# A two-layer encoder trunk: up projections with weights stationary, inverse root in the residual, biases masked ahead

## The chip, the core and the metric

The kernel runs on one core of a Trainium2 chip. The metric is the device time of one execution in microseconds (us), the median of three runs. PE is TensorE, PEld its weight loads, DVE VectorE, ACT ScalarE, POOL GpSimd; SP issues most DMAs.

## The reference, cut to what matters

```python
def rmsnorm(x, g):
    y = xf * lax.rsqrt(jnp.mean(xf * xf, axis=-1, keepdims=True) + EPS)
    return (y * g.astype(jnp.float32)).astype(x.dtype)
def swiglu(h, w1, w3, w2):
    return (jax.nn.silu(h @ w1) * (h @ w3)) @ w2
...
    for l in range(DEPTH):
        x = x + 0.5 * swiglu(rmsnorm(x, g_ff1[l]), w1_ff1[l], w3_ff1[l], w2_ff1[l])
        ...
        x = x + merged @ w_o[l]
        x = x + 0.5 * swiglu(rmsnorm(x, g_ff2[l]), w1_ff2[l], w3_ff2[l], w2_ff2[l])
    return rmsnorm(x, g_final)
```

x is 256 x 1024, D_FF is 2816, DEPTH 2. Branch b of three adds a relative bias to scores of a window on a 64-wide grid; outside the window nothing may be attended to.

## The kernel before

All matmuls run in fp32r on operands split in two parts. A weight unit is 1 MB (128 x 2048), loaded by SP into one of three slots of `raw`; ACT copies it to `whi` (`to_hi`, L396) and DVE subtracts for `wlo` (`to_lo`, L964). A product is three matmuls (`three`, L598 to L600): high by high, high by low, low by high. The x tiles are transposed and split into `xTh` and `xTl`, without the inverse root of the mean square (`rstd`), which is multiplied in behind the product. A layer is FFN 1 (33 units), QKV (18), the mixing stage (gates, branches and W_o) and FFN 2 (33).

An FFN runs over 11 chunks of 256 hidden columns. A chunk has two up units (`up`; the first 512 of x's features, then the last) that hold 256 columns of w1 beside 256 of w3, and one down unit. Up keeps a 128 x 128 block of x stationary and moves 512 weight columns, 24 matmuls a unit (`unit_rows`), into banks 4 and 5 (banks 6 and 7 for chunk 1). ACT takes silu of the w1 half (`gates_silu`, L434), DVE multiplies the w3 half, `rstd` and it into `h` (`gated_h`, L1007); PE transposes `h` with four 128 x 128 transposes (`turn_h`, L695), ACT and DVE split the result into `hTh` and `hTl` (L426, L1001), and `down` of the chunk before moves 512 columns of w2, 24 matmuls, into banks 0 to 3. PE's order in a chunk is up, `turn_h` of the chunk before, up, down of the chunk before; in the last chunk `turn_h` of the last chunk stands in the middle of that down. Chunks 2 to 9 are a hardware loop. Each engine has its program in order by hand, with semaphores.

The QKV stage already has units the other way round (`unit_columns`): weights stationary, x moving 256 wide, 48 matmuls a unit; its row of `rstd` along the free dimension comes from ones times a diagonal (L805). In the mixing stage each step has a unit of gates or of a branch, the scores of one pair of heads, transposes of probabilities (L851), and values. The biases of pairs 4 to 7 are loaded by SP as windows of `rpb` (L265), POOL adds the mask (L373, 128 x 1024 elements, once per pair and layer), and DVE adds the result to the scores (`add_bias`, L1160).

## Time and profile before

| | |
|---|---|
| median of 3 runs | 1299.23 us (1298.26 to 1299.87) |
| profiled execution | 1298.48 us, its span 1296.5 us |
| PE busy | 1282.9 us (99%) |
| weight loads busy | 1083.4 us (84%) |
| DVE, ACT, POOL busy | 789.7, 622.2, 40.5 us |
| granted TensorE clock, mean | 0.998 of full |

The span is the profiled execution from its first to its last record. Matmuls are pipelined: a row's own length (0.39 us for 512 columns) is longer than the distance to the next row's start, and it is the distance that a matmul costs PE.

### The profile page before, as it was taken

The page shows a single profiled execution, that of the slowest core. Times are in us where ns is not written, and L with a number is a line of the kernel's source. Part 1 is how long each engine was busy: PE and PEld are TensorE (multiplying, and loading weights), DVE is VectorE, ACT ScalarE, POOL GpSimd, SP SyncE. Part 2 cuts the span into 40 slices and gives each one's busy share as a digit, 9 for nine tenths or more (in the row PEclk, how much of TensorE's full clock was granted, in tenths as well). Part 3 has the DMA queues.
Part 4 walks back from the last instruction along what each step waited for, and adds up shares of the span by engine and source line. Part 5 has one row for each costly group of instructions (what it writes and reads, how often), then busy time and mean ns, then how long its engine had stood idle before and what let it go on. Part 6 is the DMA issues. An engine that isn't in the chain of part 4 may idle for free.

```text
span 1296.5 us, 16746 instructions
## 1 busy us (share of the span) xinstructions
PE 1282.9 (99%) x6707; PEld 1083.4 (84%) x6707; DVE 789.7 (61%) x1015; ACT 622.2 (48%) x749; POOL 40.5 (3%) x53
## 2 busy tenths in 40 slices
PE   8999999999999999999999999999999999999998
PEld 6888889998788888888888888899987888888886
DVE  6455546446997864555475445655479887655444
ACT  6434444435766454344454443443377554534443
POOL 0200000000200000000000000000003000000000
PEclk9999999999999999999999999999999999999999
DMA  8555545564845445555455555465557445555551
GB/s 288 209 178 188 192 166 192 195 216 140 218 126 179 166 182 198 179 184 192 167 190 195 193 179 181 160 210 192 183 186 208 127 163 195 186 187 194 191 178 52
DMA packets 57051, 236.74 MB, mean 183 GB/s; under 512 B 21104, under 2 KB 27504, under 8 KB 30248
## 3 DMA queue, kind: packets, MB, share of 16 engines
q1 hardware_dynamic: 55856, 234.44, 52.7%
q10 hardware_dynamic: 1112, 1.57, 0.4%
q8 instruction: 36, 0.59, 0.2%
q14 instruction: 15, 0.12, 0.0%
q0 software_dynamic: 32, 0.02, 0.0%
HBM read 234.94 MB, written 1.07 MB: 182 GB/s over the span
## 4 chain that ended last, share of the span: by engine, by line
PE 92%; DVE 5%; issue 1%; ACT 1%; DMA 0%; POOL 0%; POOLq 0%; ACTq 0%; DVEq 0%
PE bank L598 29%; PE bank L600 29%; PE bank L599 29%; DVE wlo L964 1%; PE bank L695 1%; DVE probs L1233 1%; PE bank L667 1%; PE bank L851 1%; DVE pTl L1187 1%; PE bank L865 1%; DMA params<-in_params 0%; DVE hTl_last L1085 0%; DVE hTl L1190 0%; DVE sneg L1160 0%; ACT whi L396 0%
## 5 line engine op out<-in xcount | busy, mean ns | idle before, releaser
L964 DVE TENSOR_TENSOR wlo<-raw,whi 128x2048 fp32r<-128x2048 f32 x209 | 478.5, 2291 | 295.3 <-ACT whi L396 295.1
L396 ACT ACTIVATE whi<-raw 128x2048 fp32r<-128x2048 f32 x209 | 398.9, 1910 | 259.8 <-PE bank L600 257.8
L598 PE MATMUL bank<-whi,xTh 128*128 128x512 f32 x1072 | 424.8, 396 | 0.0
L600 PE MATMUL bank<-whi,xTl 128*128 128x512 f32 x1072 | 418.3, 390 | 0.0
L599 PE MATMUL bank<-wlo,xTh 128*128 128x512 f32 x1072 | 417.6, 390 | 0.0
L600 PEld LDWEIGHTS bank<-whi,xTl 128*128 128x128 f32 x1072 | 201.2, 188 | 43.0
L598 PEld LDWEIGHTS bank<-whi,xTh 128*128 128x128 f32 x1072 | 201.4, 188 | 40.4 <-issue 0.9
L599 PEld LDWEIGHTS bank<-wlo,xTh 128*128 128x128 f32 x1072 | 201.6, 188 | 39.6
L598 PE MATMUL bank<-whi,hTh 128*128 128x512 f32 x320 | 124.9, 390 | 0.0
L600 PE MATMUL bank<-whi,hTl 128*128 128x512 f32 x320 | 124.6, 389 | 0.0
L599 PE MATMUL bank<-wlo,hTh 128*128 128x512 f32 x320 | 124.5, 389 | 0.0
L598 PE MATMUL bank<-xTh,whi 128*128 128x256 f32 x384 | 108.8, 283 | 0.0
L600 PE MATMUL bank<-xTh,wlo 128*128 128x256 f32 x384 | 108.7, 283 | 0.0
L599 PE MATMUL bank<-xTl,whi 128*128 128x256 f32 x384 | 108.7, 283 | 0.0
L426 ACT ACTIVATE hTh<-bank 128x512 fp32r<-128x512 f32 x40 | 23.9, 598 | 154.1 <-PE bank L695 154.1
L434 ACT ACTIVATE silu<-bank,rstd 128x256 f32<-128x256 f32 x88 | 41.7, 474 | 110.3 <-PE bank L600 110.3
L1001 DVE TENSOR_TENSOR hTl<-bank,hTh 128x512 fp32r<-128x512 f32 x40 | 27.7, 692 | 85.1 <-ACT hTh L426 85.1
L599 PEld LDWEIGHTS bank<-xTl,whi 128*128 128x128 f32 x384 | 73.7, 192 | 0.2
L598 PEld LDWEIGHTS bank<-xTh,whi 128*128 128x128 f32 x384 | 73.7, 192 | 0.2
L600 PEld LDWEIGHTS bank<-xTh,wlo 128*128 128x128 f32 x384 | 73.7, 192 | 0.0
L600 PEld LDWEIGHTS bank<-whi,hTl 128*128 128x128 f32 x320 | 60.1, 188 | 12.5
L599 PEld LDWEIGHTS bank<-wlo,hTh 128*128 128x128 f32 x320 | 60.1, 188 | 12.4
(144 smaller groups left out, 1128.2 us busy)
## 6 DMA issues: line engine op xcount, KB each, us to landing
raw<-in_stream SPq DMA_DIRECT2D x209, 1024.0 KB, 4.7
bias<-t_rows SPq DMA_DIRECT2D x24, 256.0 KB, 6.5
bias<-in_rpb SPq DMA_DIRECT2D x16, 256.0 KB, 5.9
raw<-in_stream SPq DMA_DIRECT2D x11, 256.0 KB, 7.0
x<-in_x SPq DMA_DIRECT2D x4, 256.0 KB, 5.8
gate<-in_g_final ACTq DMA_DIRECT2D x1, 512.0 KB, 3.7
out_y<-nat SPq DMA_DIRECT2D x1, 512.0 KB, 2.7
raw<-in_stream ACTq DMA_DIRECT2D x1, 256.0 KB, 3.8
```

The costliest lines, as they stand in the source:

```text
L396: act.activation(whi[:, s, :], raw[:, s, :], ACT.Copy).then_inc(hi_ready, 1)
L426: act.activation((hTh_last if last else hTh)[:, :, :], bank[turned][:, :].rearrange("p (a b) -> p a b", a=2), ACT.Copy).then_inc(h_hi, 1)
L434: act.activation(silu[:, t, :], bank[ab + t][:, 0:FC], ACT.Silu, scale=rstd[:, 0, t:t + 1]).then_inc(silu_done, 1)
L598: pe.matmul(dst, sh, mh, start=start, stop=False)
L599: pe.matmul(dst, sh, ml, start=False, stop=False)
L600: return pe.matmul(dst, sl, mh, start=False, stop=stop)
L667: last = pe.transpose(bank[6 + q % 2][:, k * P:(k + 1) * P], src[:, t, c:c + P], ident[:, :])
L695: last = pe.transpose(bank[turned][:, j * S + t * P:j * S + (t + 1) * P], h[:, t, j * P:(j + 1) * P], ident[:, :])
L851: last = pe.transpose(bank[4 + m][:, kb * S + t * P:kb * S + (t + 1) * P], probs[:, m, t, kb * P:(kb + 1) * P], ident[:, :])
L865: last = pe.matmul(bank[6][:, t * P:(t + 1) * P], pTa[:, kb, t * P:(t + 1) * P], v[:, b, kb, blk * P:(blk + 1) * P], start=kb == 0, stop=k ...
L964: dve.tensor_tensor(wlo[:, s, :], raw[:, s, :], whi[:, s, :].bitcast(F32), ALU.subtract).then_inc(unit_split, 1)
L1001: dve.tensor_tensor(lo[:, :, :], bank[turned][:, :].rearrange("p (a b) -> p a b", a=2), hi[:, :, :].bitcast(F32), ALU.subtract).then_inc(h ...
```

## The change

From chunk 1 on, an up unit keeps 128 x 128 blocks of the weights stationary and moves x: `whi` moves the high and low parts of x side by side (512 columns, hence the new tile `xT`), `wlo` the high part (256). Four banks (4 to 7) hold four blocks of 128 hidden columns; the left half holds products of the high part, the right those of the low. ACT copies the right halves to SBUF (`copy_halves`), DVE adds the left ones (`sum_halves`), multiplies the w1 blocks by a row of `rstd` (`ff_row`, made once per FFN by two matmuls), ACT takes silu, DVE multiplies (`gate_later`). The result lies transposed already, so `turn_h` is left for chunk 0 alone. The w3 half gets no `rstd`; the residual multiplies by `rstd[:, 1]`, which is half of it, instead of by 0.5. Chunk 0 keeps its form and moves to banks 0 and 1. The eight masked biases are made in FFN 1 of layer 0, one per chunk: SP loads, POOL masks, SP stores to `masked` in DRAM; the mixing stages load the finished ones.

```diff
+MASK_AT = [6 + 3 * j for j in range(DEPTH * BLK + 1)]
...
-        xTh = sb("xTh", [P, KC, S], F32R)
-        xTl = sb("xTl", [P, KC, S], F32R)
+        xT = sb("xT", [P, KC, 2, S], F32R)
+        xTh, xTl = xT[:, :, 0, :], xT[:, :, 1, :]
...
+        ff_row, ff_diag, ff_ones = o[:, 0, 0:S], o[:, 0, S:2 * S], o[:, 1, 0:P]
...
+        masked = nc.dram_tensor("masked", [DEPTH * BLK, P, 2 * TILES * S], F32, kind="Internal").ap()
...
+            def load_unmasked(j):
+                l, blk, ring = j // BLK, j % BLK, j % 2
+                if j >= 2:
+                    sp.wait_ge(masked_stored, 16 * (j - 1))
...
+            def store_masked(j):
+                sp.wait_ge(bias_masked, j + 1)
+                sp.dma_start(masked[j, :, :], bias[:, j % 2, :, :, :].rearrange("p m t k -> p (m t k)")).then_inc(masked_stored, 16)
...
+                    sp.dma_start(bias[:, ring, :, :, :].rearrange("p m t k -> p (m t k)"), masked[l * BLK + blk, :, :]).then_inc(bias_landed[ring], 16)
                     return
...
+                    if l == 0 and u in MASK_AT:
+                        j = MASK_AT.index(u)
+                        if j >= 1:
+                            store_masked(j - 1)
+                        if j < DEPTH * BLK:
+                            load_unmasked(j)
                 sp.wait_ge(t5_stored, 16)
+                sp.wait_ge(masked_stored, 16 * DEPTH * BLK)
...
                 if l:
                     inverse_rms(l, 0)
+                if l == 0:
+                    pool.wait_ge(mask_landed, 16)
+                    for j in range(DEPTH * BLK):
+                        pool.wait_ge(bias_landed[j % 2], 32 * (j // 2 + 1))
...
+                        pool.tensor_tensor(tiles, tiles, every, ALU.add).then_inc(bias_masked, 1)
                 inverse_rms(l, 1)
...
-                for s in range(4 * BB, 4 * BB + 4):
-                    pool.wait_ge(bias_landed[s % 2], n_bias(l, s))
...
-                    pool.tensor_tensor(tiles, tiles, every, ALU.add).then_inc(bias_masked, 1)
...
+                pool.memset(ff_ones, 1.0).then_inc(ff_ones_set, 1)
...
-            def h_to_hi(l, f, c, last=False, turned=6):
-                act.wait_ge(h_turned, n_chunk(l, f, c))
-                act.activation((hTh_last if last else hTh)[:, :, :], bank[turned][:, :].rearrange("p (a b) -> p a b", a=2), ACT.Copy).then_inc(h_hi, 1)
...
+            def h_to_hi(l, f, c, down_done=None):
+                act.wait_ge(gated, n_later(l, f, c))
+                if down_done is not None:
+                    act.wait_ge(unit_used, down_done + CREDIT)
+                act.activation((hTh_last if down_done is None else hTh)[:, :, :], h[:, :, :], ACT.Copy).then_inc(h_hi, 1)
...
+            def copy_halves(l, f, c, u, i):
+                for blk in range(BLK):
+                    if blk == 0:
                         act.wait_ge(half_done, n_unit(l, u, i))
-                    else:
+                    if blk == 2:
                         act.wait_ge(unit_used, n_unit(l, u, i) + CREDIT)
...
+                        act.wait_ge(h_split, n_chunk(l, f, c - 1))
+                    part = slice(blk % 2 * S, (blk % 2 + 1) * S)
+                    act.activation((h_flat if blk >= 2 else silu_flat)[:, part], bank[4 + blk][:, S:2 * S], ACT.Copy).then_inc(half_copied, 1)
+            def later_silu(l, f, c):
+                act.wait_ge(a_scaled, n_scaled_a(l, f, c))
+                act.activation(silu_flat, silu_flat, ACT.Silu).then_inc(silu_done, 1)
...
-                def chunk(c, u, i, last=False, ab=4):
-                    h_to_hi(l, f, c - 1, turned=6 if ab == 4 else 4)
+                def chunk(c, u, i, first=False, last=False):
+                    if first:
+                        first_h_to_hi(l, f)
+                    else:
+                        h_to_hi(l, f, c - 1, down_done=n_unit(l, u - 1, i))
                     to_hi(l, u + 3, i)
-                    gates_silu(l, f, c, u + 1, i, ab)
+                    copy_halves(l, f, c, u + 1, i)
+                    later_silu(l, f, c)
                     to_hi(l, u + 4, i)
                     if last:
-                        h_to_hi(l, f, c, last=True)
+                        h_to_hi(l, f, c)
                     to_hi(l, u + 5, i)
...
-                ab, ab1 = [[bank[4 + 2 * k + t][:, :] for t in range(TILES)] for k in range(2)]
+                ab = [bank[0][:, :], bank[1][:, :]]
                 opening = l == f == 0
-                def up(c, u, i, a):
-                    free = (lambda: pe.wait_ge(gated, n_gated(l, f, c - 1, 0)), lambda: pe.wait_ge(gated, n_gated(l, f, c - 1, 1)))
-                    unit_rows(l, u, i, xTh, xTl, 4 * a, ab, a == 0, a == 1, before=free if a == 0 else (None, None))
-                def up_beside(u, a):
-                    unit_rows(l, u, 0, xTh, xTl, 4 * a, ab1, a == 0, a == 1, pieces=opening and a == 0)
-                def turn_h(c, turned=6):
-                    pe.wait_ge(gated, n_gated(l, f, c, 1))
+                def up_columns(c, u, i, a, first=False):
+                    s, by_piece = slot_of(u), opening and first and a == 0
+                    if not by_piece:
+                        pe.wait_ge(unit_split, n_unit(l, u, i) + CREDIT)
...
+                        if a == 0 and k == 0 and not first:
+                            pe.wait_ge(summed, n_summed(l, f, c - 1, blk))
+                        w = slice(k * 512 + blk * P, k * 512 + (blk + 1) * P)
+                        both = xT[:, 4 * a + k, :, :].rearrange("p a s -> p (a s)")
+                        ends = a == 1 and k == 3
+                        if not ends:
+                            pe.matmul(bank[4 + blk][:, :], whi[:, s, w], both, start=a == 0 and k == 0, stop=False)
+                        last = pe.matmul(bank[4 + blk][:, 0:S], wlo[:, s, w], xT[:, 4 * a + k, 0, :], start=False, stop=False)
+                        if ends:
+                            last = pe.matmul(bank[4 + blk][:, :], whi[:, s, w], both, start=False, stop=True)
+                        if (k, blk) == (3, 1):
+                            last.then_inc(half_done, 1)
+                    last.then_inc(unit_used, 1)
+                def turn_first_h():
+                    pe.wait_ge(gated, n_first(l, f, 1))
                     for t in range(TILES):
                         for j in range(2):
-                            last = pe.transpose(bank[turned][:, j * S + t * P:j * S + (t + 1) * P], h[:, t, j * P:(j + 1) * P], ident[:, :])
+                            last = pe.transpose(bank[2][:, j * S + t * P:j * S + (t + 1) * P], h[:, t, j * P:(j + 1) * P], ident[:, :])
                     last.then_inc(h_turned, 1)
+                def row_of_rstd():
+                    pe.wait_ge(ff_ones_set, l + f + 1)
+                    pe.wait_ge(ff_diag_ready, 2 * l + f + 1)
+                    for t in range(TILES):
+                        w = slice(t * P, (t + 1) * P)
+                        last = pe.matmul(bank[3][:, w], ff_ones, ff_diag[:, w], start=True, stop=True)
+                    last.then_inc(ff_row_product, 1)
...
-                        if n == 0 and before_last:
-                            turn_h(CHUNKS - 1)
...
-                up_beside(u0 + 2, 0)
-                turn_h(0, turned=4)
+                up_columns(1, u0 + 2, 0, 0, first=True)
+                turn_first_h()
+                row_of_rstd()
...
-                    pe.matmul(bank[5][0:T5_HEADS, :], t5_sb[:, :], v[0:32, 0, 0, :], start=True, stop=True).then_inc(t5_product, 1)
-                up_beside(u0 + 3, 1)
-                down(0, u0 + 4, 0, True, False)
+                    pe.matmul(bank[1][0:T5_HEADS, :], t5_sb[:, :], v[0:32, 0, 0, :], start=True, stop=True).then_inc(t5_product, 1)
+                up_columns(1, u0 + 3, 0, 1, first=True)
+                pe.wait_ge(ff_row_ready, 2 * l + f + 1)
                 if opening:
                     pe.wait_ge(t5_biased, 1)
-                def chunk(c, u, i, last=False):
-                    up(c, u, i, 0)
-                    turn_h(c - 1)
-                    up(c, u + 1, i, 1)
-                    down(c - 1, u + 2, i, False, False, before_last=last)
+                down(0, u0 + 4, 0, True, False)
+                def chunk(c, u, i):
+                    up_columns(c, u, i, 0)
+                    up_columns(c, u + 1, i, 1)
+                    down(c - 1, u + 2, i, False, False)
...
-                dve.scalar_tensor_tensor(out=x[:, t, w], in0=bank[q][:, :], scalar=0.5, in1=x[:, t, w], op0=ALU.mult,
+                dve.scalar_tensor_tensor(out=x[:, t, w], in0=bank[q][:, :], scalar=rstd[:, 1, t:t + 1] if after_ffn else 0.5, in1=x[:, t, w], op0=ALU.mult,
...
+            def h_to_lo(l, f, c, last=False):
                 hi, lo = (hTh_last, hTl_last) if last else (hTh, hTl)
                 dve.wait_ge(h_hi, n_chunk(l, f, c))
-                dve.tensor_tensor(lo[:, :, :], bank[turned][:, :].rearrange("p (a b) -> p a b", a=2), hi[:, :, :].bitcast(F32),
-                                  ALU.subtract).then_inc(h_split, 1)
-            def gated_h(l, f, c, ab=4):
+                dve.tensor_tensor(lo[:, :, :], h[:, :, :], hi[:, :, :].bitcast(F32), ALU.subtract).then_inc(h_split, 1)
+            def first_h(l, f, j):
+                dve.wait_ge(rstd_ready, n_norm(l, j))
                 for t in range(TILES):
-                    dve.wait_ge(silu_done, n_gated(l, f, c, t))
-                    dve.scalar_tensor_tensor(out=h[:, t, :], in0=bank[ab + t][:, FC:2 * FC], scalar=rstd[:, 0, t:t + 1],
-                                             in1=silu[:, t, :], op0=ALU.mult, op1=ALU.mult).then_inc(gated, 1)
+                    r = dve.tensor_scalar(ff_diag[:, t * P:(t + 1) * P], ident[:, :], rstd[:, 0, t:t + 1], None, ALU.mult)
+                r.then_inc(ff_diag_ready, 1)
+                for t in range(TILES):
+                    dve.wait_ge(silu_done, n_first(l, f, t))
+                    dve.tensor_tensor(h[:, t, :], bank[t][:, FC:2 * FC], silu[:, t, :], ALU.mult).then_inc(gated, 1)
+            def sum_halves(l, f, c):
+                for blk in range(BLK):
+                    dve.wait_ge(half_copied, n_summed(l, f, c, blk))
+                    part = slice(blk % 2 * S, (blk % 2 + 1) * S)
+                    sums = (h_flat if blk >= 2 else silu_flat)[:, part]
+                    dve.tensor_tensor(sums, bank[4 + blk][:, 0:S], sums, ALU.add).then_inc(summed, 1)
+                dve.wait_ge(summed, n_summed(l, f, c, 1))
+                row = bass.AP(ff_row.tensor, ff_row.offset, [list(ff_row.ap[0]), [0, 2], list(ff_row.ap[-1])])
+                dve.tensor_tensor(silu[:, :, :], silu[:, :, :], row, ALU.mult).then_inc(a_scaled, 1)
+            def gate_later(l, f, c):
+                dve.wait_ge(silu_done, n_later(l, f, c))
+                dve.wait_ge(summed, n_summed(l, f, c, 3))
+                dve.tensor_tensor(h_flat, h_flat, silu_flat, ALU.mult).then_inc(gated, 1)
...
-            def ffn(l, f, u0, following):
...
-                def chunk(c, u, i, last=False, ab=4):
-                    h_to_lo(l, f, c - 1, turned=6 if ab == 4 else 4)
+                def chunk(c, u, i, first=False, last=False):
+                    if first:
+                        first_h_to_lo(l, f)
+                        dve.wait_ge(ff_row_product, 2 * l + f + 1)
+                        dve.tensor_copy(ff_row, bank[3][:, 0:S]).then_inc(ff_row_ready, 1)
+                    else:
+                        h_to_lo(l, f, c - 1)
                     to_lo(l, u + 3, i)
...
-                    gated_h(l, f, c, ab)
...
+                    sum_halves(l, f, c)
                     if last:
+                        gate_later(l, f, c)
                         h_to_lo(l, f, c, last=True)
                     to_lo(l, u + 4, i)
                     if not last:
+                        gate_later(l, f, c)
                         to_lo(l, u + 5, i)
...
-                    if b == BB:
-                        dve.wait_ge(bias_masked, l * 4 + (s - 4 * BB + 1))
-                    else:
-                        dve.wait_ge(bias_landed[ring], n_bias(l, s))
+                    dve.wait_ge(bias_landed[ring], n_bias(l, s))
```

PE in the loop over chunks, from the end of the first up unit to the beginning of the second, before:

```order
L599 MATMUL bank5<-wlo,xTh 128x512
L600 MATMUL bank5<-whi,xTl 128x512
L598 MATMUL bank5<-whi,xTh 128x512
L599 MATMUL bank5<-wlo,xTh 128x512
L600 MATMUL bank5<-whi,xTl 128x512
L695 MATMUL bank6<-ident,h 128x128 x4
L637 REGISTER_ALU
L598 MATMUL bank4<-whi,xTh 128x512
```

and with the change:

```order
L766 MATMUL bank7<-xT,wlo 128x256
L765 MATMUL bank7<-xT,whi 128x512
L766 MATMUL bank7<-xT,wlo 128x256
L765 MATMUL bank7<-xT,whi 128x512
L766 MATMUL bank7<-xT,wlo 128x256
L751 REGISTER_ALU
L765 MATMUL bank4<-xT,whi 128x512
```

The transposes of `h` (L695) are gone from between the units; a unit now has a 512-wide and a 256-wide matmul in turn.

DVE's loop body before (from the split of `h` on), and with the change (from the first sum on; the split of `h`, L1095, and one `wlo` stand ahead):

```order
L1001 TENSOR_TENSOR hTl<-bank,hTh 128x512
L963 ISA
L964 TENSOR_TENSOR wlo<-raw,whi 128x2048
L1006 ISA
L1007 SCALAR_TENSOR_TENSOR h<-bank,rstd,silu 128x256
L1006 REGISTER_ALU
L1007 SCALAR_TENSOR_TENSOR h<-bank,rstd,silu 128x256
L963 REGISTER_ALU
L964 TENSOR_TENSOR wlo<-raw,whi 128x2048
L963 REGISTER_ALU
L964 TENSOR_TENSOR wlo<-raw,whi 128x2048
```

```order
L1112 TENSOR_TENSOR silu<-bank,silu 128x256
L1109 REGISTER_ALU
L1112 TENSOR_TENSOR silu<-bank,silu 128x256
L1109 REGISTER_ALU
L1112 TENSOR_TENSOR h<-bank,h 128x256 x2
L1115 TENSOR_TENSOR silu<-silu,o 128x512
L1052 REGISTER_ALU
L1053 TENSOR_TENSOR wlo<-raw,whi 128x2048
L1118 REGISTER_ALU
L1120 TENSOR_TENSOR h<-h,silu 128x512
L1052 REGISTER_ALU
L1053 TENSOR_TENSOR wlo<-raw,whi 128x2048
```

Two products with the bank became four sums (L1112), a scaling (L1115) and a product (L1120), all between the same three splits of weights, and the split of `h` (L1095) reads SBUF.

ACT in the last chunk, from the split of the chunk before's `h` to the next stage's weights, before and with the change:

```order
L426 ACTIVATE hTh<-bank 128x512
L396 ACTIVATE whi<-raw 128x2048
L434 ACTIVATE silu<-bank,rstd 128x256 x2
L396 ACTIVATE whi<-raw 128x2048
L426 ACTIVATE hTh_last<-bank 128x512
L396 ACTIVATE whi<-raw 128x2048
```

```order
L472 ACTIVATE hTh<-h 128x512
L436 ACTIVATE whi<-raw 128x2048
L490 ACTIVATE silu<-bank 128x256 x2
L490 ACTIVATE h<-bank 128x256 x2
L494 ACTIVATE silu<-silu 128x512
L436 ACTIVATE whi<-raw 128x2048
L472 ACTIVATE hTh_last<-h 128x512
L436 ACTIVATE whi<-raw 128x2048
```

The copy to `hTh_last` follows the silu over the same weight copy as before, but that silu now has four copies and DVE's sums ahead of it.

## Rows read from the trace of the kernel before

**Rows 1.** The page: span, and busy us, share and instructions of each engine
```profile
span 1296.5 us, 16746 instructions
...
PE 1282.9 (99%) x6707; PEld 1083.4 (84%) x6707; DVE 789.7 (61%) x1015; ACT 622.2 (48%) x749; POOL 40.5 (3%) x53
```

**Rows 2.** Timeline of PE (start us, us, engine, line, op): a chunk of the first FFN
```profile
112.56 0.39 PE L600 MATMUL bank<-whi,xTl 128*128 128x512 f32 x1
112.79 0.60 PE L695 MATMUL bank<-ident,h 128*128 128x128 f32 x4
113.14 0.48 PE L598 MATMUL bank<-whi,xTh 128*128 128x512 f32 x1
...
129.60 0.60 PE L695 MATMUL bank<-ident,h 128*128 128x128 f32 x4
```

**Rows 3.** Timeline of PE: the two changes of moving width in QKV
```profile
233.35 0.28 PE L600 MATMUL bank<-xTh,wlo 128*128 128x256 f32 x1
233.47 0.40 PE L598 MATMUL bank<-whi,xTh 128*128 128x512 f32 x1
...
244.15 0.39 PE L600 MATMUL bank<-whi,xTl 128*128 128x512 f32 x1
244.38 0.28 PE L598 MATMUL bank<-xTh,whi 128*128 128x256 f32 x1
```

**Rows 4.** Timeline of PE: the row of inverse roots in QKV, and what follows
```profile
209.99 0.60 PE L805 MATMUL bank<-h,silu 128*128 128x128 f32 x4
210.35 0.36 PE L598 MATMUL bank<-xTh,whi 128*128 128x256 f32 x1
```

**Rows 5.** Groups by shape, weight load, ACT, DVE: shapes xcount | busy us, mean ns | idle
```profile
L599 PEld LDWEIGHTS bank<-xTl,whi 128*128 128x128 f32 x384 | 73.7, 192 | 0.2
...
L396 ACT ACTIVATE whi<-raw 128x2048 fp32r<-128x2048 f32 x209 | 398.9, 1910 | 259.8 <-PE bank L600 257.8 <-DMA raw<-in_stream 1.7 <-POOL rstd L330 0.2
...
L491 ACT ACTIVATE hTh_last<-qkT 128x512 fp32r<-128x512 f32 x24 | 15.1, 631 | 44.6 <-PE bank L600 44.6
...
L964 DVE TENSOR_TENSOR wlo<-raw,whi 128x2048 fp32r<-128x2048 f32 x209 | 478.5, 2291 | 295.3 <-ACT whi L396 295.1
...
L1085 DVE TENSOR_TENSOR hTl_last<-qkT,hTh_last 128x512 fp32r<-128x512 f32 x24 | 17.5, 729 | 0.0
...
L1114 DVE COPY h<-bank 128x256 f32<-128x256 f32 x2 | 0.8, 424 | 0.7 <-PE bank L805 0.7
```

**Rows 6.** Timelines of PE and ACT: last chunk of the first FFN
```profile
185.93 0.39 PE L598 MATMUL bank<-whi,hTh 128*128 128x512 f32 x1
...
186.13 0.47 ACT L434 ACTIVATE silu<-bank,rstd 128x256 f32<-128x256 f32 x1 [2.25 <-PE bank L600]
```

**Rows 7.** Timelines of POOL and DVE: a mask addition, and one DVE form beside and without it
```profile
343.96 2.40 POOL L373 TENSOR_TENSOR bias<-bias,mask 128x1024 f32<-128x1024 f32 x1 [3.76 <-DMA bias<-in_rpb]
...
344.26 2.39 DVE L1190 TENSOR_TENSOR hTl<-v,hTh 128x256 fp32r<-128x256 f32 x1
...
365.11 0.41 DVE L1190 TENSOR_TENSOR hTl<-v,hTh 128x256 fp32r<-128x256 f32 x1
```

**Rows 8.** Timeline of PE, mixing stages: first matmul after the transposes of a step
```profile
341.94 0.47 PE L598 MATMUL bank<-whi,xTh 128*128 128x512 f32 x1
...
352.70 0.47 PE L598 MATMUL bank<-whi,xTh 128*128 128x512 f32 x1
...
362.46 0.48 PE L598 MATMUL bank<-whi,xTh 128*128 128x512 f32 x1
...
371.35 0.47 PE L598 MATMUL bank<-whi,oTh 128*128 128x512 f32 x1
...
982.17 0.47 PE L598 MATMUL bank<-whi,xTh 128*128 128x512 f32 x1
...
992.03 0.47 PE L598 MATMUL bank<-whi,xTh 128*128 128x512 f32 x1
...
1001.76 0.47 PE L598 MATMUL bank<-whi,xTh 128*128 128x512 f32 x1
```

More of the change, by code:

```diff
@@ L114, in build @@
         h = sb("h", [P, TILES, FC])
+        h_flat, silu_flat = (part[:, :, :].rearrange("p a b -> p (a b)") for part in (h, silu))
         rms_row, rms_diag = h[:, 0, :], h[:, 1, :]
@@ L223, in n_bias @@
         def n_bias(l, s):
-            per = {BC: 2, BB: 2, BA: 1}
-            return l * (16 * sum(per[q // 4] for q in range(s % 2, PAIRS, 2))) + 16 * sum(per[q // 4] for q in range(s % 2, s + 1, 2))
+            per = {BC: 2, BB: 1, BA: 1}
+            return 16 * DEPTH * BLK + l * (16 * sum(per[q // 4] for q in range(s % 2, PAIRS, 2))) + 16 * sum(per[q // 4] for q in range(s % 2, s + 1, 2))
         def o_turns(b, half):
@@ L709, in down_to_tail, with down @@
                             last.then_inc(tail_done, 1)
-                def down(c, u, i, start, stop, before_last=False):
+                def down(c, u, i, start, stop):
                     last_chunk = stop
@@ L1045, in chunk @@
                     if not last:
+                        gate_later(l, f, c)
                         to_lo(l, u + 5, i)
-                chunk(1, u0 + 2, 0, ab=6)
+                chunk(1, u0 + 2, 0, first=True)
                 with dve.Fori(0, CHUNKS - 3) as i:
```

84 lines of the change are left out of this document (56 added, 28 removed).

## The prediction

> **What bounds the kernel now.** I read the page first: PE is busy for 99% of the span [rows 1], and DVE and ACT, at 61% and 48%, have room. So only two things can move the time: what PE is given to do, and where it stands still. For the first I read PE's timeline by distances between starts, not by the lengths of rows. A chunk of an FFN, from one turning of `h` to the next, is 16.81 us and holds 72 matmuls of 512 columns and one turning [rows 2]. The down unit of the last chunk holds 24 such matmuls and one turning in 5.91 us [rows 6]. The difference, 10.90 us for 48 matmuls, gives 0.227 us for one, as the start-to-start distance of two neighbours does (0.23) [rows 2]; what is left for the turning is 0.46 us (0.48 if the matmul is rounded down), of which 0.35 is the distance to the next matmul and the rest a slow first one behind it. I take 0.47. Nothing else fits into the chunk: PE never waits in an FFN's loop. For the second I read the steps of the mixing stages. A step is 8.89 us when nothing disturbs it, and four steps are longer: 10.76, 9.76, 9.86 and 9.73 us [rows 8], 4.6 us too long together. They lie where POOL adds the masks. One addition holds POOL for 2.40 us, and a DVE operation that starts in it takes 2.39 us where its like takes 0.41 without one [rows 7]. So DVE's probabilities come late, and PE waits for them.
>
> **The change, part by part.**
>
> Turnings. Chunks 1 to 10 of four FFNs lose theirs: 40 x 0.47 = 18.8 us off PE, all of it on the path, since PE is the bound and has no wait there.
>
> Up units. The columns that pass are the same (24 x 512 before; 16 x 512 and 16 x 256 now), but there are 32 matmuls for 24. A 256-wide one is followed by the next after 0.12 us, also where that next is 512 wide, and a 512-wide one by a 256-wide one after 0.23 [rows 3]: a change of width costs nothing of its own. A unit becomes 16 x (0.227 + 0.12) = 5.552 us for 24 x 0.227 = 5.448, 0.105 more; 80 units make 8.4 us, on the path. The lower bound is nothing, if what exceeds the pure rate went with the columns (half of 0.227 is 0.1135); the row of 0.12 says otherwise, and it comes from weights that stand still under a moving x, as here. The Trainium skill ("TensorE: Matmul & The Clock Gate", section "Wait — 56ns, not 53.3ns?") gives a warm matmul its columns at 2.4 GHz plus a fixed 2.5 ns. By that eight more matmuls cost 0.02 us a unit, 1.6 us in all, and the estimate would be 6.8 us lower; the trace does not agree, as the rows exceed the pure rate by about 13 ns at either width, so the sum keeps 8.4.
>
> Row of inverse roots. Once per FFN two matmuls of fp32; the same pair in QKV takes 0.36 us [rows 4]. 4 x 0.36 = 1.4 us, on the path. DVE's copy of the row (0.42 us, L1114 in [rows 5]) has the second up unit, 5.5 us, to hide in; so have the two diagonal products ahead of the first `h`, since DVE waits for the silus there anyway.
>
> Evacuation in the loop. Let D be the start of a down unit. ACT begins what waits for the up unit's end at D + 0.20 [rows 6]. Two copies of 256 columns at no more than the silu's 0.47 us [rows 6], in part overlapped, end at D + 1.05; the last sum (0.42, as the copy from a bank of that size) at D + 1.5; the scaling (0.73, the two-SBUF-input form of 512 columns) at D + 2.1; the silu (0.63) at D + 2.8; the next weights' copy (1.91) at D + 4.6 and their split (2.29) at D + 6.9 [rows 5]. PE wants the first block's bank at D + 5.4, 3.9 us after the last sum, and those weights one up unit later, at D + 11.0, 4.1 us after they are there. The split of `h` comes behind two more weight splits and still has more than 5 us. DVE has 10.7 us of work in 16.55, ACT 8.9. So I cost it at nothing. With one set of banks instead of a spare, the cover is these 3.9 us: past that, PE pays every microsecond in each of 36 chunks.
>
> Last chunk. There is no up unit behind it to hide in. The copy to `hTh_last` still stands behind the copy of the next stage's weights, and the latter now behind a longer chain: silu at D + 2.8, product meanwhile, weights at D + 4.6, copy of `h` (0.63) at D + 5.15, split (0.73) at D + 5.9 [rows 5]. Before, PE began the last down at D + 5.91 [rows 6]; without the turning it would at D + 5.45. So about 0.47 us of wait, in three FFNs (the fourth has no next weights to copy, and the chain ends 1.8 us earlier): 1.4 us. Bounds: 0 and, with half the chain again, 3 x 1.5. What is late next is DVE's `wlo` of the next stage, behind the split: until D + 8.1, and behind it the first residual (some 0.7, by the 0.73 of 512 columns), until D + 8.7. PE turns that quarter when half of the last down has passed, at D + 5.9 + 2.7 = D + 8.6: no margin is left there, but no more than 0.1 us is lost either, and `wlo` itself is wanted only behind the last down.
>
> Masks. The eight additions leave the mixing stages: the four long steps fall to 8.89 us, 4.6 us off. DVE then has its probabilities 2 us earlier than in those steps, so I see no next waiter close behind; PE's own work sets the step. Bounds 0 and 4.6. The masked bias comes by one DMA where two and POOL stood, two steps ahead. In FFN 1 of layer 0 the additions fall once per chunk on a DVE with 4.1 us of slack: they can hold it for 2 us each, and I cost that at nothing. The loads of windows, the stores and the loads of masked tiles go in SP's queue between weight loads; each wait for a store is for an addition three units, some 16 us, back. The weights landing late by such a load have more than 7 us before ACT wants them (a slot is free two units ahead). Nothing.
>
> Residual with a scalar from a tile: same instruction, same shape, beside matmuls except in the tail, nothing that I can price.
>
> Sum, against the profiled execution: 1298.5 - 18.8 + 8.4 + 1.4 + 1.4 - 4.6 = 1286.3 us. The median of the runs stands 0.75 us above the profiled execution, so I forecast **1287.0 us**.
>
> **The rivals.**
>
> 1. *The mixing steps stay long.* Another operation of DVE, its full list in such a step, could be as late as the held one. For it: the chain of the step runs through DVE. Against: the undisturbed steps of both layers are 8.89 us alike, and the held time (2 us) exceeds what PE waits (0.9 to 1.9). Time: 1287.0 + 4.6 = 1291.6. Chance 8%.
>
> 2. *The evacuation is longer than priced.* Its copies, sums and silu exist in no row in this form. If the chain of the last chunk is 1 us longer, 3 us more: 1290; in the loop it has 3.9 us to go. Chance 6%.
>
> 3. *The excess of a matmul goes with columns, or is as small as the page of the skill has it.* Then splitting costs nothing to 1.6 us: 1278.6 to 1280.2. Against it is the 0.12 [rows 3]. Chance 2%.
>
> 4. *Slower: the pair of matmuls costs more than its two rows.* The next block's weights are loaded while 256 columns pass, and one load is 192 ns long in the trace [rows 5], more than the 120 ns of its cover. In QKV each 256-wide matmul covers such a load without loss, but there every load is followed by 256 columns. There are 1280 pairs; the gain of 12.2 us is gone at 9.5 ns a pair, and if the 72 ns of difference showed in full the time would be 1287 + 92 = 1379. Against it: a 512-wide matmul behind a 256-wide one starts after 0.12 [rows 3]. Chance 2%.
>
> 5. *Slower too: the masks hold DVE in the FFN.* The rows show an addition holding a DVE operation for 2.0 us [rows 7]; `wlo`, the scaling, the product and the split of `h` read two tiles of SBUF, as the held one did. If none of eight were covered, 8 x 2.0 = 16 us: 1303. It decides where a chunk's slack of 3.9 us is used up, which one addition cannot do alone. The Trainium skill ("SBUF — State Buffer", section "Who interferes with whom") states the lock: DVE with two SBUF inputs and a POOL instruction that reads SBUF exclude each other for the whole instruction, whoever comes second. The trace agrees, and by this rule the new DVE steps of the change are all exposed to it, more than the old ones that read a bank. Chance 2%.
>
> That the change does something else than it says I exclude: the order of instructions shows the turnings gone and the widths as described.
>
> **How the numbers follow.** My forecast has 80%, the rivals 8, 6, 2, 2 and 2. Within the forecast the turning may be 0.44 to 0.48, the last chunk's wait 0 to 1 us each: about 1284.5 to 1289. To hold 8 in 10 and reach into rivals 1 and 2, the range goes from 1284 to 1291.5. About 0.2%, 2.6 us, is what a measurement of this kernel tells from no change. Faster by over 0.2% are the forecast, rivals 1, 2 and 3, and a rest is kept for what I have not seen: 0.94. Slower are rivals 4 and 5: 0.04. In between 0.02.
>
> **What would show it.** Right: chunks of 16.55 us from down to down; pairs at 0.35 us; no wait of PE for L1112's sums; a wait of some 0.4 us before the last down in three FFNs, for DVE's split; all steps of the mixing stages with neighbourhood pairs at 8.9 us; POOL's eight additions in FFN 1 of layer 0, with DVE operations held beside them but no wait of PE. Wrong: a PE wait once per chunk for a sum or for `wlo`; pairs above 0.355 us; steps that stay at 9.8 us.

## The result, and the profile after

The change makes the kernel faster, but by a quarter of the forecast: 1295.46 us, the median of 8 runs (1293.7 to 1296.41), beside 1298.4 for the kernel before, a ratio of 0.9973 [0.9964, 0.9982]. Forecast were 1287.0 us and a range up to 1291.5. The profiled execution took 1295.57 us, where the sum had 1286.3 for it: of 12.2 us, 9.3 did not come. Of these, 1.6 us are the opening's clock (below); without them the time would still lie outside the range.

The page of the kernel after, the lines that answer to [rows 1] and two of its DMA groups:

```profile
span 1293.3 us, 18344 instructions
...
PE 1282.6 (99%) x7203; PEld 1102.6 (85%) x7203; DVE 852.5 (66%) x1187; ACT 666.0 (52%) x869; POOL 42.3 (3%) x56
...
masked<-bias SPq DMA_DIRECT2D x8, 512.0 KB, 6.9
bias<-masked SPq DMA_DIRECT2D x8, 512.0 KB, 4.6
```

PE is busy as long as before (1282.6 us for 1282.9), with 496 matmuls more. What it waits for, by line, is small: no line names L1112's sums or a bias, and the only new one is the last down unit's wait for DVE's split of `h`, in three FFNs as forecast (us in total, times, longest; the time shown is idle time, and the rest of the gap lies in the record ahead, as read below).

```profile
PE bank L682 <- ACT xT L453: 1.5, 2, 0.8
PE bank L858 <- DVE sneg L1032: 1.5, 1, 1.5
PE bank L662 <- DVE hTl_last L1095: 0.7, 3, 0.2
PE bank L688 <- DVE wlo L1044: 0.3, 1, 0.3
```

So the loss is inside PE's work. PE's timeline after (start us, us), the start of two up units, their end with the down unit behind them, and the next up unit:

```profile
109.39 0.39 PE L765 MATMUL bank<-xT,whi 128*128 128x512 f32 x1
109.62 0.28 PE L766 MATMUL bank<-xT,wlo 128*128 128x256 f32 x1
109.73 0.40 PE L765 MATMUL bank<-xT,whi 128*128 128x512 f32 x1
109.97 0.28 PE L766 MATMUL bank<-xT,wlo 128*128 128x256 f32 x1
110.08 0.40 PE L765 MATMUL bank<-xT,whi 128*128 128x512 f32 x1
110.33 0.28 PE L766 MATMUL bank<-xT,wlo 128*128 128x256 f32 x1
110.45 0.40 PE L765 MATMUL bank<-xT,whi 128*128 128x512 f32 x1
...
120.66 0.40 PE L662 MATMUL bank<-whi,hTh 128*128 128x512 f32 x1
...
126.11 0.39 PE L765 MATMUL bank<-xT,whi 128*128 128x512 f32 x1
```

The down unit is as before, 5.45 us (120.66 to 126.11). The two up units take 11.27 (109.39 to 120.66), 5.635 each, where 5.552 was forecast and 5.448 had been. Three pairs take 1.06 us (109.39 to 110.45), 0.353 each, for 0.347 forecast. The single steps behind a wide matmul (0.23, 0.24 and 0.25 here) carry the rounding of the printed starts; they are read to the nanosecond below. A chunk, from up unit to up unit, is 16.72 us where [rows 2] give 16.81: the turning is gone, and 0.38 of its 0.47 us has come back, where 0.21 was forecast.

The row of inverse roots (L785) and the first turning (L777), in FFN 1 and FFN 2 of layer 0:

```profile
29.43 0.60 PE L777 MATMUL bank<-ident,h 128*128 128x128 f32 x4
29.87 0.61 PE L785 MATMUL bank<-o 128*128 128x128 f32 x4
30.41 0.59 PE L834 MATMUL bank<-v,t_sb 32*12 32x512 f32 x1
...
481.31 0.60 PE L777 MATMUL bank<-ident,h 128*128 128x128 f32 x4
481.74 0.61 PE L785 MATMUL bank<-o 128*128 128x128 f32 x4
482.11 0.48 PE L765 MATMUL bank<-xT,whi 128*128 128x512 f32 x1
```

L785 holds PE for 0.54 us (29.87 to 30.41) in FFN 1, not 0.36, and for 0.37 (481.74 to 482.11) in FFN 2; there it is the turning ahead of it that takes longer, 0.43 us (481.31 to 481.74) for 0.35 before. The last chunk of FFN 1:

```profile
187.51 0.40 PE L662 MATMUL bank<-whi,hTh 128*128 128x512 f32 x1
...
193.35 0.47 PE L662 MATMUL bank<-whi,hTh_last 128*128 128x512 f32 x1 [0.22 <-DVE hTl_last L1095]
```

From one down unit to the next 5.84 us, 0.39 over the 5.45 of a unit; with the slow first matmul (0.47 long, the next one after 0.30) the wait costs 0.46.

Mixing stages, the transposes of the probabilities (L940), step by step:

```profile
342.75 1.04 PE L940 MATMUL bank<-ident,probs 128*128 128x128 f32 x8
...
351.63 1.04 PE L940 MATMUL bank<-ident,probs 128*128 128x128 f32 x8
...
360.51 1.04 PE L940 MATMUL bank<-ident,probs 128*128 128x128 f32 x8
...
369.39 1.04 PE L940 MATMUL bank<-ident,probs 128*128 128x128 f32 x8
```

8.88 us each from 342.75 to 369.39. Before, the transposes of these steps (L851) started at 350.03, 360.80 and 370.56 us, and [rows 8] have 10.76 and 9.76 for the same two. In layer 1 the five starts from 971.31 to 1006.83 us are 8.88 apart as well. That term is there in full.

The masks' new place, FFN 1 of layer 0; POOL, and then DVE:

```profile
44.79 4.46 POOL L408 TENSOR_TENSOR bias<-bias,mask 128x1024 f32<-128x1024 f32 x1
...
120.58 2.39 POOL L408 TENSOR_TENSOR bias<-bias,mask 128x1024 f32<-128x1024 f32 x1 [12.31 <-DMA bias<-in_rpb]
```

```profile
30.70 0.69 DVE L1089 TENSOR_TENSOR hTl<-bank,hTh 128x512 fp32r<-128x512 f32 x1
...
46.90 2.89 DVE L1095 TENSOR_TENSOR hTl<-h,hTh 128x512 fp32r<-128x512 f32 x1
...
105.32 0.68 DVE L1115 TENSOR_TENSOR silu<-silu,o 128x512 f32<-128x512 f32 x1
...
122.03 1.49 DVE L1115 TENSOR_TENSOR silu<-silu,o 128x512 f32<-128x512 f32 x1
```

The split of `h` takes 2.89 us beside the first addition (0.69 for the bank form of the same size), the scaling 1.49 beside a later one for 0.68 without. They are held, and PE does not wait for either: the slack covers it. POOL is held too: its first addition takes 4.46 us for 2.39, beside a split of weights that DVE had begun at 44.69 us.

One thing is not in the sum. Over 8 to 14 us of the span, the opening, TensorE's granted clock was 0.72 in the profiled execution of after and 1.00 in that of before (stretch, then busy time of each engine, clock, DMA share, GB/s):

```profile
8.00:14.00 6.00, 5.24 (x15) 3.31 (x16) 3.02 (x5) 1.48 (x3) 0.00 (x0) 0.72 1.05 398
```

PE's timeline in it:

```profile
12.02 0.63 PE L691 MATMUL bank<-whi,xT 128*128 128x512 f32 x1
12.45 0.63 PE L682 MATMUL bank<-whi,xT 128*128 128x512 f32 x1
12.88 0.63 PE L688 MATMUL bank<-wlo,xT 128*128 128x512 f32 x1
```

Matmuls of 512 columns stand 0.43 apart, which is 1.2 GHz, from about 10.5 to 13.7 us; that is 1.6 us lost: QKV's row of inverse roots starts at 211.60 us for 209.99 [rows 4], while the ten chunks ahead of it gained 0.9 us and the row and the last wait of this FFN lost as much.

The profiles of the experiments differ in the same way, so medians of two kernels can differ by the opening alone. The time from the first up matmul of chunk 1 to the end of the span leaves it out:

| profile | first up matmul of chunk 1, us | span, us | from it to the end |
|---|---|---|---|
| before | 22.17 | 1296.5 | 1274.4 |
| after | 23.79 | 1293.3 | 1269.5 |
| after, again | 24.82 | 1294.3 | 1269.5 |
| masks alone | 23.34 | 1293.0 | 1269.7 |
| grouped by four | 21.74 | 1288.9 | 1267.2 |
| by sixteen | 22.11 | 1285.2 | 1263.1 |
| by sixteen, again | 24.49 | 1287.6 | 1263.1 |
| by sixteen, masks back | 22.04 | 1289.6 | 1267.6 |

One kernel's two profiles agree in it to 0.1 us. By it the change gains 4.9 us from the opening on, not 2.9.

### The profile page after: what moved, and what is told of

The parts are those of the page before. It is cut to its first block, busy times and chain, and to the rows that moved or that the text cites. A ratio compares the mean times of both kernels' runs of the same rounds, so it can differ in the third digit from the quotient of the medians.

```text
span 1293.3 us, 18344 instructions
## 1 busy us (share of the span) xinstructions
PE 1282.6 (99%) x7203; PEld 1102.6 (85%) x7203; DVE 852.5 (66%) x1187; ACT 666.0 (52%) x869; POOL 42.3 (3%) x56
## 4 chain that ended last, share of the span: by engine, by line
PE 97%; DVE 1%; ACT 1%; issue 1%; POOL 0%; POOLq 0%; DVEq 0%; ACTq 0%
PE bank L765 20%; PE bank L662 20%; PE bank L664 19%; PE bank L663 19%; PE bank L766 12%; PE bank L768 3%; PE bank L940 1%; PE bank L731 1%; PE bank L954 1%; PE bank L858 0%; PE bank L688 0%; PE bank L691 0%; PE bank L682 0%; ACT whi L436 0%; DVE h L1112 0%
## 5 line engine op out<-in xcount | busy, mean ns | idle before, releaser
L765 PE MATMUL bank<-xT,whi 128*128 128x512 f32 x1120 | 401.8, 398 | 0.0
L766 PE MATMUL bank<-xT,wlo 128*128 128x256 f32 x1280 | 333.1, 281 | 0.0
L766 PEld LDWEIGHTS bank<-xT,wlo 128*128 128x128 f32 x1280 | 241.4, 189 | 14.2
L765 PEld LDWEIGHTS bank<-xT,whi 128*128 128x128 f32 x1120 | 210.6, 188 | 46.3 <-DVE wlo L1053 0.9
L662 PE MATMUL bank<-whi,xT 128*128 128x512 f32 x432 | 171.8, 398 | 0.0
L664 PE MATMUL bank<-whi,xT 128*128 128x512 f32 x432 | 168.5, 390 | 0.0
L663 PE MATMUL bank<-wlo,xT 128*128 128x512 f32 x432 | 168.3, 390 | 0.0
L662 PE MATMUL bank<-xT,whi 128*128 128x256 f32 x384 | 108.8, 283 | 0.0
L663 PE MATMUL bank<-xT,whi 128*128 128x256 f32 x384 | 108.7, 283 | 0.0
L664 PE MATMUL bank<-xT,wlo 128*128 128x256 f32 x384 | 108.7, 283 | 0.0
L664 PEld LDWEIGHTS bank<-whi,xT 128*128 128x128 f32 x432 | 81.1, 188 | 17.4
L663 PEld LDWEIGHTS bank<-wlo,xT 128*128 128x128 f32 x432 | 81.3, 188 | 15.6
L662 PEld LDWEIGHTS bank<-whi,xT 128*128 128x128 f32 x432 | 81.2, 188 | 15.8
L663 PEld LDWEIGHTS bank<-xT,whi 128*128 128x128 f32 x384 | 73.7, 192 | 0.2
L662 PEld LDWEIGHTS bank<-xT,whi 128*128 128x128 f32 x384 | 73.7, 192 | 0.2
L664 PEld LDWEIGHTS bank<-xT,wlo 128*128 128x128 f32 x384 | 73.7, 192 | 0.0
L490 ACT ACTIVATE h<-bank 128x256 f32<-128x256 f32 x80 | 26.4, 383 | 88.7 <-PE bank L768 88.7
```

The source lines that it names most:

```text
L490: act.activation((h_flat if blk >= 2 else silu_flat)[:, part], bank[4 + blk][:, S:2 * S], ACT.Copy).then_inc(half_copied, 1)
L662: pe.matmul(dst, sh, mh, start=start, stop=False)
L663: pe.matmul(dst, sh, ml, start=False, stop=False)
L664: return pe.matmul(dst, sl, mh, start=False, stop=stop)
L765: pe.matmul(bank[4 + blk][:, :], whi[:, s, w], both, start=a == 0 and k == 0, stop=False)
L766: last = pe.matmul(bank[4 + blk][:, 0:S], wlo[:, s, w], xT[:, 4 * a + k, 0, :], start=False, stop=False)
```

## The experiments

Each kernel ran beside the kernel before on the same chip; ratios are to that. "Two units" is, in the profile, the distance from the first matmul of a loop chunk's up units to that of its down unit. Without any cost but the steady distances of matmuls (0.2267 us at 512 columns, 0.120 at 256), 32 of each take 11.09 us.

**The kernel after, again** (no edit).

> The changed kernel once more, to see how steady its opening is. The profile of the change had the clock at half between 10.5 and 13.7 us of the span and lost 1.6 us there. If that is chance: this run lies anywhere from 1293.7 to 1296.4 us, and its own opening may be undisturbed, with the first chunk's row of inverse roots about 1.6 us earlier. If it belongs to the change: the same half clock at the same place again. An up unit of the loop lasts 5.63 us as before (11.27 for two).

1295.56 us (1293.69 to 1296.66), ratio 0.9966 [0.9952, 0.998]. The gain is real and small. In this profile the clock over 8 to 14 us was 0.61, and its first up matmul of chunk 1 is 1.0 us later still (24.82 for 23.79), while the rest is equal: the size of the opening's loss is a matter of the execution, and the range of the runs, 3 us, is as wide as it.

**Wide and narrow grouped by four**, in each block of 128 weight columns:

```diff
-                    steps = [(k, blk) for k in range(4) for blk in range(BLK)] if by_piece else [(k, blk) for blk in range(BLK) for k in range(4)]
+                    for blk in (range(0) if by_piece else range(BLK)):
...
+                        for low in ((True, False) if a == 1 else (False, True)):
+                            for k in range(4):
...
```

> Theory A, alternation: a 512-wide matmul whose weights are loaded behind a 256-wide one costs more than its own distance, so the pair is 0.352 us instead of 0.347. Grouped, one such change is left for four, and an up unit falls from 5.63 to 5.55 or 5.57 us: 76 units (four are by piece or unchanged in the first FFN) save 4.5 to 6 us against the changed kernel. Theory B, side by side: moving both parts of x with weights stationary costs more whatever stands beside it; then units stay at 5.63 us and the time stays the same.

1291.19 us (1291.04 to 1293.11), ratio 0.9938 [0.9922, 0.9955]. By the medians the same matmuls in another order gain 4.4 us; 2.3 of it are the order's (1269.5 to 1267.2 from the opening on), and the rest lies in the opening, whose clock was 1.00 in this profile. PE's timeline:

```profile
107.10 1.07 PE L762 MATMUL bank<-xT,whi 128*128 128x512 f32 x4
108.01 0.64 PE L759 MATMUL bank<-xT,wlo 128*128 128x256 f32 x4
108.48 1.09 PE L762 MATMUL bank<-xT,whi 128*128 128x512 f32 x4
109.41 0.63 PE L759 MATMUL bank<-xT,wlo 128*128 128x256 f32 x4
109.88 1.09 PE L762 MATMUL bank<-xT,whi 128*128 128x512 f32 x4
```

Four wide ones behind a down unit take 0.91 us, four wide ones behind narrow ones 0.93, four narrow ones 0.47. So the excess stands with the wide ones that follow narrow ones, and the narrow ones behind them give 0.01 back. Two units are 11.20.

**In the last chunk, the copy of `h` ahead of the next stage's weights on ACT:**

```diff
-                    to_hi(l, u + 4, i)
                     if last:
                         h_to_hi(l, f, c)
+                    to_hi(l, u + 4, i)
```

> My theory: the wait of 0.5 us before the last down of three FFNs comes from the weights' copy that stands ahead of the copy to hTh_last. With the order turned round the split is 1.8 us earlier, the waits vanish, and 1.3 to 1.5 us go. Rival: the next stage's weights are then late by the same amount; nothing is gained, and a wait shows at the first matmuls of the next stage.

1296.04 us (1294.33 to 1296.4), ratio 0.9972 [0.9962, 0.9983]: no gain, and from the opening on this profile is 0.7 us longer than after's (first up matmul of chunk 1 at 23.69, span 1293.9). The wait for `hTl_last` is gone, and its first line of waits is a new one:

```profile
PE bank L731 <- DVE x L1084: 1.6, 3, 0.5
```

Weights and their split are later now, the first residual stands behind the split on DVE, and PE's turning of it waits as long as it had for `h`. My theory missed; a moved wait was the rival, though it came at the residual and not at the next stage's weights. The 1.4 us can't be had by order on ACT alone.

**The masks ahead, alone, on the kernel before** (of the change, only `load_unmasked`, `store_masked`, the one load of a masked tile and POOL's additions).

> My theory: all the measured gain is the masks' (the steps of the mixing stages lost 4.6 us), and the up units with the turnings gone are worth nothing. The kernel before with the masks ahead alone is then 4.6 us faster than before, about 1294 us, as fast as the whole change or 1 us faster. Rival: the FFN part is worth something that the opening of the profile hid, and the masks alone stay 1 to 3 us behind the whole change.

1295.1 us (1293.51 to 1295.72), ratio 0.9959 [0.9944, 0.9973]. The masks alone give nearly as much as the whole change, 4.7 of 4.9 us from the opening on. The up projection, turnings and all, is worth next to nothing as the change orders it.

**The wide matmul cut in two of 256 columns:**

```diff
-                            pe.matmul(bank[4 + blk][:, :], whi[:, s, w], both, ...
+                            pe.matmul(bank[4 + blk][:, 0:S], whi[:, s, w], both[:, 0:S], ...
+                            pe.matmul(bank[4 + blk][:, S:2 * S], whi[:, s, w], both[:, S:2 * S], ...
```

> Each 512-wide matmul of the up units is cut into two 256-wide ones, so that no width changes inside a unit: 48 matmuls. If the excess of the pair (0.352 us where 0.227 + 0.120 were due) comes from the change of width or from the wide matmul, a unit lasts 48 x 0.120 = 5.76 us to the hundredth, as in QKV. If moving these operands is dearer at any width, it lasts 5.85 us or more. Either way slower than the changed kernel, by 10 us at 5.76.

1305.72 us, one run. Two units are 11.51 us, which is 96 matmuls at 0.120 (11.52): no excess, with every weight load under 256 columns. So it is not rival 4's mechanism, a load too long for a cover of 256 columns.

**The low weights moving both parts too:**

```diff
-    last = pe.matmul(bank[4 + blk][:, 0:S], wlo[:, s, w], xT[:, 4 * a + k, 0, :], ...
+    last = pe.matmul(bank[4 + blk][:, :], wlo[:, s, w], both, ...
```

> The low part of the weights moves both parts of x too (the product of the low parts is added, which the kernel leaves out): 32 matmuls of 512 columns a unit and no change of width. If the excess comes from the change of width: 32 x 0.2267 = 7.25 us. If the wide matmul over both parts of x is itself dearer (the 0.2355 us to the next start that the change shows): up to 32 x 0.2355 = 7.54 us.

1423.23 us, one run. Two units are 14.51 us, 64 x 0.2267: no excess. Moving both parts of x costs no more than any 512 columns.

**All 16 wide ones of a unit, then all 16 narrow ones, and the next unit the other way round:**

```diff
+                    for step in ((wide, narrow) if a == 0 else (narrow, wide)):
+                        for blk, k in pairs:
+                            last = step(blk, k)
```

> All 16 wide matmuls of a unit stand together and all 16 narrow ones: one change of width for sixteen. Grouping by blocks of four took a unit from 5.63 to 5.60 us only, so the theory that every narrow-to-wide change costs 5 ns gives 5.555 us here and 1.8 us less per execution than grouping by four; the rival, that the wide matmul is dearer by itself, gives 5.60 us and no difference to grouping by four.

1287.45 us (1287.18 to 1288.85), ratio 0.9913 [0.9896, 0.9929], span 1285.2 us. PE's timeline:

```profile
73.90 3.79 PE L757 MATMUL bank<-xT,whi 128*128 128x512 f32 x16
77.53 4.00 PE L764 MATMUL bank<-xT,wlo 128*128 128x256 f32 x32
81.36 3.82 PE L757 MATMUL bank<-xT,whi 128*128 128x512 f32 x16
85.02 0.39 PE L662 MATMUL bank<-whi,hTh 128*128 128x512 f32 x1
```

16 wide in 3.63 us, 32 narrow in 3.83 (0.120 each), 16 wide in 3.66: 11.12 in all, 0.02 to 0.03 over the pure rates. Nothing new waits: the sums have their blocks later than before, and the cover of 3.9 us takes that.

**The narrow one a block behind its wide one** (ahead of it in the second unit), so that neighbours write different banks and widths still alternate over most of a unit:

```diff
+                    for at in range(len(pairs) + 4 if pairs else 0):
+                        if at < len(pairs):
+                            last = lead(*pairs[at])
+                        if at >= 4:
+                            last = lag(*pairs[at - 4])
```

> Wide and narrow alternate as in the change, but the narrow one writes the bank of a neighbouring block. If the excess comes from two matmuls of different width that follow each other in one bank, a unit falls from 5.63 to 5.55 or 5.57 us. If it comes from the change of width or from the wide matmul, it stays at 5.63 us.

1294.19 us, one run; two units 11.25. The excess stays, so it isn't that both write the same bank.

**Grouped by sixteen, again** (the same kernel).

> The version with sixteen wide and sixteen narrow matmuls together, once more with more rounds, against the kernel before: 1287.2 to 1289 us, ratio about 0.992. Its opening may show the half clock this time; then the run is 1.5 to 2 us longer.

1287.29 us (1286.95 to 1289.75), ratio 0.9906 [0.9889, 0.9923]. By the medians it beats the two kernels by 11.8 and about 8 us; from the opening on by 11.3 and 6.4. So of the 8, some 2 are the opening's, whose clock stood at 1.00 in one profile of this kernel and at 0.50 in the other.

**Grouped by two** (two wide, two narrow):

```diff
+                    for at in range(0, len(pairs), 2):
+                        for step in ((wide, narrow) if a == 0 else (narrow, wide)):
+                            for blk, k in pairs[at:at + 2]:
+                                last = step(blk, k)
```

> Two wide, two narrow, and so on: 15 to 16 narrow-to-wide changes in two units. Theory 1, each change costs the same 5 ns that strict alternation shows: two units last 11.094 + 16 x 0.005 = 11.18 us. Theory 2, a change costs the 15 to 17 ns that grouping by four (7 changes, 11.20 us) and by sixteen (1 change, 11.11 us) show, and strict alternation hides two of three: 11.094 + 16 x 0.016 = 11.35 us, longer than strict alternation (11.265).

1291.68 us, one run, in an execution with 0.72 over 8 to 14 us; two units 11.14, below the 11.18 of the first theory and far from the 11.35 of the second, which falls. But a price for each change of width, the first theory's, doesn't fit exactly either.

**Grouped by sixteen, masks again in the mixing stages** (the kernel before in `n_bias`, `load_bias` and POOL's additions):

> The grouped version with the masks added in the mixing stages again, as before the change. The four long steps return: 4.6 us slower than the grouped version, about 1292 us; and the up units stay at 11.11 us for two, so that the FFN part alone, grouped, is worth about 7 us against the kernel before. Rival: with other timing in the FFNs the additions fall elsewhere and cost less than 3 us.

1292.88 us (1291.76 to 1292.96), ratio 0.995 [0.9934, 0.9967], span 1289.6. Its first line of waits is the old one:

```profile
PE bank L942 <- DVE probs L1356: 3.5, 4, 1.4
```

By the spans the masks are worth 4.4 us here (1289.6 to 1285.2), and the up projection, grouped, 6.9 (1296.5 to 1289.6). All three profiles have the clock at 1.00 over 8 to 14 us.

The excess of two units over the steady distances, by what changes in the stream. The trace keeps starts to the nanosecond, and two units are the mean of the 36 loop chunks; the steady distances give 11.091 us, which is a third of the two units with all of 256 columns plus half of those with all of 512. In the kernel after, the narrow one stands first at the end of each block of the second unit, so there are 28 changes from narrow to wide.

| order | narrow to wide, in two units | two units, us | excess, us | for one change, ns |
|---|---|---|---|---|
| alternating (after) | 28 | 11.267 | 0.176 | 6 |
| alternating, other bank | 23 | 11.247 | 0.156 | 7 |
| by two | 15 | 11.142 | 0.051 | 3 |
| by four | 7 | 11.195 | 0.104 | 15 |
| by sixteen | 1 | 11.113 | 0.022 | 22 |
| all of 256 columns; all of 512 | 0 | 11.513; 14.507 | 0 | |

The distances to the next start, in ns, tell why a change has no one price. In the run grouped by sixteen they are 234, 236, 228, 232 and 231 behind the first five wide matmuls that follow narrow ones, and 227 from then on: 28 ns more than five steady ones, paid behind the change and not at it. The first two narrow ones behind wide ones take 113 and 119 instead of 120 each. By four, all four wide ones are long (233, 236, 229, 232). Alternating, the single wide ones take 236, 233 and 241 in turn and the narrow ones between them 113, 117 and 120: 1.060 us for three pairs. So what a change costs depends on how many wide matmuls follow it before the width changes again, and a part is given back by the narrow ones.

Shown: an excess is there only where widths change, neither the bank nor the load under 256 columns nor both parts of x makes it, it lies in up to five wide matmuls behind a narrow one, and grouping by sixteen takes nearly all of it away. Open: what in the array or its queue it is; no run here separates that.

## Why the prediction was wrong, by its steps

**The step that failed** is the up units': "a change of width costs nothing of its own". It was read from two pairs of neighbours in QKV [rows 3]. The distance from 233.35 to 233.47 us is what the narrow matmul costs, and the wide one at 244.15 stands behind other wide ones. What a wide one costs behind a narrow one stands in the rows that follow in the same trace, which the prediction does not use:

```profile
233.70 0.40 PE L599 MATMUL bank<-wlo,xTh 128*128 128x512 f32 x1
233.94 0.39 PE L600 MATMUL bank<-whi,xTl 128*128 128x512 f32 x1
234.17 0.40 PE L598 MATMUL bank<-whi,xTh 128*128 128x512 f32 x1
234.40 0.39 PE L599 MATMUL bank<-wlo,xTh 128*128 128x512 f32 x1
234.63 0.39 PE L600 MATMUL bank<-whi,xTl 128*128 128x512 f32 x1
```

Five wide matmuls, from 233.47 to 234.63 us, take 1.16 us where five steady ones take 1.13: the excess was in the trace of the kernel before. It could not be multiplied by the number of changes either: 0.02 to 0.03 us for each of 28 changes in 40 chunks would be 22 to 34 us, and 7.0 came, 5.5 ns for each of 1280 pairs, since one wide matmul behind each change shows only a part of it. The term was +8.4 and measured 80 x (5.635 - 5.448) = +15.0. (With the steady distance of 0.2267 the unit before is 5.44 and the term +15.5, and the turning comes out at 0.48 instead of 0.47; their sum stays the same.) The true difference of the two rows, 0.2267 + 0.120, was right, as the kernels with one width show. Rival 4 had the danger, with the gain gone at 9.5 ns a pair, at 2%: something like it came, at 5.5 ns, by another mechanism. And the sign named for it, "pairs above 0.355 us", was too coarse: the pairs are at 0.353, and they cost over half of the gain.

**Turnings**, -18.8: right. They are gone, the down unit is unchanged, and without the excess the sum nearly arrives: it had 1286.3 us for an execution with the opening undisturbed, and the kernel grouped by sixteen took 1287.35 in such a one.

**Row of inverse roots**, +1.4: 0.45 us an FFN instead of 0.36, 1.8 in all. In FFN 1 of layer 0 the row takes 0.54 and the turning 0.44 for 0.53 before; in FFN 2 the row takes 0.37 and the turning 0.43 for 0.35.

**Last chunk**, +1.4: right in size (0.46 for 0.47, three FFNs), in place and in releaser. That the residual behind it had no margin was right too, and agrees with the second experiment, where PE waits for that residual. The bound of 3 x 1.5 does not come out of its own premise: half the chain again, from D + 0.2 to D + 5.9, would make each wait some 3.3 us. The forecast's own spread, "about 1284.5 to 1289", comes out at 1285.2 to 1289.8 from its two terms.

**Evacuation in the loop**, nothing: right. No wait for a sum stands in the waits, with blocks in order or with all of them finishing late.

**Masks**, -4.6: right, in all steps, and confirmed by the masks alone (4.7 us from the opening on) and by the masks back (4.5). Rival 5 is seen in its mechanism, DVE held by up to 2.2 us, and costs nothing, as argued; the lock that the Trainium skill states ("SBUF — State Buffer", section "Who interferes with whom") is what these rows show. With the fixed 2.5 ns that the Trainium skill gives a warm matmul ("TensorE: Matmul & The Clock Gate", section "Wait — 56ns, not 53.3ns?") the estimate was lower still, 1280.2 us. The trace does not agree with it here either: 96 matmuls of 256 columns took 11.51 us, 13 ns each over their columns at 2.4 GHz.

**The opening's clock**, in no step: +1.6 in the execution profiled and 2.6 in the other profile of this kernel (24.82 for 22.17 at the first up matmul of chunk 1).

With what was measured: 1298.5 - 18.8 + 15.0 + 1.8 + 1.4 - 4.6 + 1.6 = 1294.9, for 1295.6. Of the 0.7 us left, 0.3 lie outside the span (2.3 us beside it, 2.0 before), and 0.4 stay unexplained.

## What to carry to other kernels

What a change between two kinds of instruction costs can stand several rows behind it, so one pair of neighbours does not price it, and two rows rounded to 0.01 us can't be multiplied by a thousand: take the price from a long stretch in the very order that the change will have, or keep half a rounding step per instruction as a bound (here 6.4 us, which the range lacked). Where matmuls of two widths share a stretch on a bound TensorE, put each width together, as far as banks and evacuation let it: the same work in another order gave 6.4 us of 1295 here. Before comparing two medians that differ by a few us, compare the openings of their profiles. And measure each part of a change alone: the masks' 4 to 5 us had hidden that the larger edit gave next to nothing.

## What the hardware showed that I had not expected

Alternating matmuls of 512 and 256 columns cost 5 to 6 ns a pair over the two steady distances, in a period of three pairs (236, 233 and 241 ns behind the wide one). In the opening, the granted clock over 8 to 14 us differs between executions of one kernel: 0.72 and 0.61 for after, 0.50 in one profile of the kernel grouped by sixteen and 1.00 in the other. It was 0.72 with the masks alone too, so it does not need the new up units. That pair of one kernel shows its price: the spans are 1287.6 and 1285.2 us, and the 2.4 us between them are there at the first up matmul of chunk 1 (24.49 for 22.11). In the profile of after, PE had waited 0.78 and 0.76 us for ACT's copy of the turned x, at 7.86 and 9.85 us, ahead of the fall; the grouped kernel waited 1.9 us for it in all, and its clock stood at 1.00. So these waits alone don't decide it, and what does is open.
